# Gate and up projections as seven products of 2x2 blocks, with part sums carried between PSUM banks

### What does this kernel compute?

```python
D_MODEL = 1024; BATCH = 4; SEQ = 4096; D_FF = 2816

def swiglu(h, w_gate, w_up, w_down):
    return (jax.nn.silu(h @ w_gate) * (h @ w_up)) @ w_down

x = x + 0.5 * swiglu(rms_norm(x, norm_ffn1), ffn1_w_gate, ffn1_w_up, ffn1_w_down)
h = rms_norm(x, norm_mix)
v, B, C, u = split(h @ w_in, 4)                        # 512 columns each
y_a = B * causal_depthwise_conv3(C * v)
y_b = scale * groupwise_linear(trailing_mean(u) - u)   # windows 2, 4, 8, 16
x = x + concat(y_a, y_b) @ w_out
x = x + 0.5 * swiglu(rms_norm(x, norm_ffn2), ffn2_w_gate, ffn2_w_up, ffn2_w_down)
return rms_norm(x, norm_final)
```

### What was edited?

With the two token tiles of a pair as rows, the two halves of the 1024 input channels as inner blocks and gate and up as columns, gate and up of a hidden chunk form a 2x2 by 2x2 block product. It is computed with seven block products (4 matmuls each) in place of eight. The scheme is that of Winograd: five differences of blocks of h per pair (`sums`), four sums of weight blocks per slab (`wsums`, VectorE, bf16), and sums of the products, which are built by letting a product go on in the bank of an earlier one and by copying a bank to another before its chain divides. In the first group slabs 0 and 1 of each FFN stay direct. The second group is cut into two tiles of 516, each of two parts of 258, which form two pairs. The working buffers of the mixer and the weight sums share one region; the ring has four slots; w_in alternates between the two tiles; the second group's last tile is loaded a second time, early, for its first norm.

```diff
-WIDTHS = (512, 512, 512, 264, 256)
-GROUPS = ((0, 1), (2, 3, 4))
+GROUPS = ((512, 512), (516, 516))
...
-NSLOT = 6
+NSLOT = 4
...
-NSILU = 3
+NSILU = 4
+NT = 3
+WSUM_ENG = 'dve'
+BANK_A = (0, 1)
+BANK_E = (2, 3)
+BANK_BC = (4, 5, 6)
...
+            def sums(self, late=0.0):
+                q, qr, x, xr = self.quarter, self.quarter_reg, self.extra, self.extra_reg
+                self.op = {"a11": (q(0, 0), qr(0, 0)), "a22": (q(1, 1), qr(1, 1))}
...
+                sub("s4", x(2), xr(2), q(1, 0), qr(1, 0), q(0, 0), qr(0, 0))
+                sub("s1", x(0), xr(0), q(1, 1), qr(1, 1), q(0, 0), qr(0, 0))
+                sub("s2", x(1), xr(1), q(0, 1), qr(0, 1), q(0, 0), qr(0, 0))
+                sub("s5", q(1, 0), qr(1, 0), q(1, 0), qr(1, 0), q(1, 1), qr(1, 1))
+                sub("s3", q(0, 1), qr(0, 1), q(0, 1), qr(0, 1), q(1, 1), qr(1, 1))
+        def wsums(k, s):
...
+            def op(o, oreg, x, xreg, y, yreg, alu):
+                S.add(WSUM_ENG, lambda e: e.tensor_tensor(out=o, in0=x, in1=y, op=alu), reads=xreg + yreg, writes=oreg,
+                      name="wsum", cost=ns_wsum(1024), late=1500.0)
+            t = [(tsum(b, i), tsum_reg(b, i)) for i in range(3)]
+            q = [(quarter(i), rreg(i)) for i in range(4)]
+            op(*t[0], *q[0], *q[2], ALU.add)
+            op(*t[1], *t[0], *q[1], ALU.subtract)
+            op(*t[2], *q[3], *t[1], ALU.subtract)
+            op(*q[0], *q[0], *q[1], ALU.subtract)
+            return {"t1": t[0], "t2": t[1], "t3": t[2], "t4": q[0], "b12": q[1], "b21": q[2], "b22": q[3]}
+        OFFS = (("p4", -1), ("p1", 0), ("p2", 4), ("p7", 5), ("p3", 8), ("p5", 9), ("p6", 17))
+        def strassen(k, items, hooks={}):
+            events = sorted((7 * n + off, p, n) for n in range(len(items)) for p, off in OFFS)
...
+                if p == "p1":
+                    st["b"] = BANK_BC[nxt("bc", 3)]
+                    B = st["b"]
+                    go(A, "t1", "a11", True)
+                    seeded(B)
+                    copy(banks[B][:, 0:W], banks[A][:, 0:W], ("ps", B), A)
+                elif p == "p4":
+                    go(E, "b12", "s4", True)
+                    i = st["e4"] = nxt("e4", 2)
+                    copy(e4[:, i, 0:W], banks[E][:, 0:W], ("e4", i), E)
+                elif p == "p2":
+                    go(A, "t2", "s1", False)
+                    S.add("dve", lambda e, i=st["e4"], A=A, E=E, W=W: e.tensor_tensor(out=banks[E][:, 0:W], in0=e4[:, i, 0:W],
+                                                                     in1=banks[A][:, 0:W], op=ALU.add),
+                          reads=[("e4", st["e4"]), ("ps", A)], writes=[("ps", E)], name="dsum", cost=ns_dve(W))
+                elif p == "p7":
+                    go(st["b"], "b21", "s2", False)
+                    st["sl"] = do_silu(pr.l, st["b"])
+                elif p == "p3":
+                    go(A, "t3", "a22", False)
+                    st["c"] = BANK_BC[nxt("bc", 3)]
+                    C = st["c"]
+                    seeded(C)
+                    S.add("dve", lambda e, i=st["e4"], A=A, W=W: e.tensor_tensor(out=c22[:, i, 0:W], in0=e4[:, i, 0:W],
+                                                                               in1=banks[A][:, 0:W], op=ALU.add),
+                          reads=[("e4", st["e4"]), ("ps", A), ("c22", st["e4"])], writes=[("c22", st["e4"]), ("psx", A)], name="c22", cost=ns_dve(W))
+                    copy(banks[C][:, 0:W], banks[A][:, 0:W], ("ps", C), A, [("psx", A)])
+                elif p == "p5":
+                    go(E, "t4", "s5", False)
+                    do_hmul(pr.r, f, do_silu(pr.r, E), c22[:, st["e4"], 0:W], ("c22", st["e4"]))
+                else:
+                    go(st["c"], "b22", "s3", False)
+                    do_hmul(pr.l, f, st["sl"], banks[st["c"]][:, 0:W], ("ps", st["c"]))
...
-        gateup(1, [A, B], 2, begin=2)
+        AB = Pair(A, B, 0)
+        PC, PD = Pair(*C.parts, 0), Pair(*Dt.parts, 258)
+        AB.sums()
+        strassen(1, [(s, fi, AB) for s in range(2, 11) for fi in range(2)])
...
-        gateup(2, [A, B], 3)
+        ND = 2
+        for t in (A, B):
+            for s in range(ND):
+                direct(2, s, [t], 1 if s == 0 else 0)
...
+        AB.sums()
+        strassen(2, [(s, fi, AB) for s in range(ND, 11) for fi in range(2)])
...
-        gateup(1, [C, Dt, E], 5, hooks={1: lambda: initial_norm(Dt, step=300.0), 2: lambda: initial_norm(E, step=300.0)})
+        def second(skew):
+            out = [(s, fi, p) for p in (PC, PD) for s in range(skew) for fi in range(2)]
+            return out + [(s, fi, p) for s in range(skew, 11) for p in (PC, PD) for fi in range(2)]
+
+        strassen(1, second(2))
...
-        gateup(2, [C, Dt, E], 3)
...
+        strassen(2, second(2))
```

More of the change, by code:

```diff
@@ L297, in plan, with cells, __init__, part @@
                     op.sigidx = n
[L299 to L306, removed]
-        return t
[L309 to L319, removed]
+def cells(edges, lo, hi):
+    assert lo in edges and hi in edges, (edges, lo, hi)
+    return [e for e in edges if lo <= e < hi]
+class Unit:
+    def __init__(self, i, name, tok0, w, col, xslot, xcol, parts=1):
+        self.i, self.name, self.tok0, self.W, self.col = i, name, tok0, w, col
+        self.xslot, self.xcol = xslot, xcol
+        self.sq = []
+        self.early = False
+        self.is_first = i == 0 and tok0 == 0
+        self.cells = cells(CEDGES, col, col + w)
+        self.xcells = cells(XEDGES[xslot], xcol, xcol + w)
+        self.lo = 0
+        self.parts = [self]
+        if parts > 1:
+            self.parts = [self.part(f"{name}{k}", k * w // parts, w // parts) for k in range(parts)]
+    def part(self, name, lo, w):
+        t = Unit(self.i, name, self.tok0 + lo, w, self.col + lo, self.xslot, self.xcol + lo)
+        t.lo = lo
+        return t
+def make_units():
+    units, tok0 = [], 0
+    for g, ws in enumerate(GROUPS):
+        col = 0
+        for w in ws:
+            i = len(units)
+            units.append(Unit(i, "ABCD"[i], tok0, w, col, *XHOME[i], parts=-(-w // WMAX)))
+            tok0 += w
+            col += w
+    return units
 def build_program():
@@ L415, in acc_reg @@
         def acc_reg(t):
[L416 removed]
+            return [("acc", p) for p in t.cells]
         def hregs(t):
@@ L462, in mm_one, with product, emit @@
                 reads=reads, writes=[("ps", bank)], name=name + "1", cost=ns_pe(W))
+        def product(bank, W, pairs, reads, fresh, name):
+            n = len(pairs)
+            if fresh:
+                bank_w[bank] = W
+            assert bank_w[bank] >= W
+            def emit(pe, bank=bank, W=W, pairs=pairs):
+                ins = None
+                for i, (l, r) in enumerate(pairs):
+                    ins = pe.matmul(banks[bank][:, 0:W], lhsT=l, rhs=r, start=(fresh and i == 0), stop=(i == n - 1),
+                                    skip_group_check=True)
+                return ins
+            S.add("pe", emit, reads=reads, writes=[("ps", bank)], name=name, cost=n * ns_pe(W))
         def norm_accum(t, c, short=False):
@@ L503, in norm_finish @@
[L503 to L509, removed]
+            for u in t.parts:
+                W = u.W
+                bank = float_bank()
+                bank_w[bank] = W
+                n = len(t.sums)
+                lo = u.lo if u is not t else 0
+                for k, (r, reg) in enumerate(t.sums):
+                    S.add("pe", lambda pe, bank=bank, r=r, k=k, n=n, W=W, lo=lo: pe.matmul(
+                        banks[bank][:, 0:W], lhsT=ones[:, :], rhs=r(lo, lo + W), start=(k == 0), stop=(k == n - 1)),
+                        reads=[reg, ("ones",)], writes=[("ps", bank)], name="ss", cost=ns_pe(W), floating=True)
+                norm_ln(t, u, bank)
@@ new lines, in norm_finish, with norm_ln @@
+            norm_apply(t, gi, final, late, step, paired)
+        def norm_ln(t, u, bank):
+            last = u is t.parts[-1]
+            before = [] if u is t.parts[0] else rstd_reg(t.parts[0])
+            S.add("act", lambda e, u=u, bank=bank: e.activation(out=rstd_ap(u), in_=banks[bank][:, 0:u.W], func=AF.Ln,
+                                                                bias=epsb[:, 0:1], scale=1.0),
+                  reads=[("ps", bank), ("eps",)] + before, writes=rstd_reg(u), name="ln" if last else "lnp",
+                  cost=ns_act(u.W), table="ln")
@@ L574, in gu_work @@
                 fi += take
[L576 to L591, removed]
@@ L595, in down @@
+        def down(k, units, after, tail=None):
             for half in range(2):
-                for t in tiles:
-                    W = t.W
+                for t in units:
                     for d in range(4 * half, 4 * half + 4):
[L599 to L607, removed]
+                        for u in t.parts:
+                            W = u.W
+                            slot = get_slab(("dn", k, d))
+                            bank = next_bank()
```

(58 more changed lines are left out.)

406 lines of the change are left out of this document (268 added, 138 removed).

### What does the profiler show before the change?

How to read it: one execution, slowest core, us unless ns; L and a number is a source line. 1 busy time by engine, 2 the same in 40 slices (tenths; PEclk the granted TensorE clock), 3 DMA queues, 4 the chain that set the end, 5 groups by cost and what they waited for, 6 DMA issues and landing times.

```text
span 1125.8 us, 17450 instructions; the slowest of 8 cores (1122.7 to 1125.8 us)
## 1 busy us (share of the span) xinstructions
PE 1102.1 (98%) x6368; PEld 621.5 (55%) x6368; DVE 413.0 (37%) x808; ACT 312.4 (28%) x645; POOL 51.5 (5%) x101
## 2 busy tenths in 40 slices
PE   5999999999999999999999999999999999999997
PEld 2644444444444444444446766576576576666656
DVE  3411211248774112232445222223877722222225
ACT  4411111124533114111225212112455421112123
POOL 1100000000000000000000000000000000000000
PEclk9999999999999999999999999999999999999999
DMA  9984221742762645226492862225709617322124
GB/s 184 172 156 82 52 52 27 117 77 46 115 110 38 112 77 134 55 40 112 75 208 108 128 111 53 52 33 86 122 1 145 119 31 121 64 52 53 27 52 152
DMA packets 25060, 99.95 MB, mean 89 GB/s; under 512 B 2832, under 2 KB 9104, under 8 KB 18832
## 3 DMA queue, kind: packets, MB, share of 16 engines
q0 software_dynamic: 13968, 81.93, 42.7%
q1 hardware_dynamic: 10320, 16.36, 4.5%
q10 hardware_dynamic: 688, 0.54, 0.1%
HBM read 172.32 MB, written 8.42 MB: 161 GB/s over the span
## 4 chain that ended last, share of the span: by engine, by line
PE 96%; DMA 2%; DVE 1%; ACT 1%; issue 0%; SPq 0%; DVEq 0%; ACTq 0%; POOLq 0%
PE ps L452 88%; PE ps L460 8%; DMA xs<-xT 1%; DMA ring<-wst 1%; DVE hb L524 0%; PE ps L500 0%; DVE xs L518 0%; DVE xs L736 0%; ACT silu L544 0%; ACT rstd L507 0%; ACT rstd L510 0%; ACT sq L474 0%; SPq L769 0%; DVE hid L547 0%; DVEq L849 0%
## 5 line engine op out<-in xcount | busy, mean ns | idle before, releaser
L452 PE MATMUL ps<-hb,ring 128*128 128x512 bf16 (+2 forms) x3800 | 659.6, 335 | 0.0
L452 PEld LDWEIGHTS ps<-hb,ring 128*128 128x128 bf16 x3800 | 371.8, 98 | 281.5
L452 PE MATMUL ps<-hid,ring 128*128 128x512 bf16 (+2 forms) x1864 | 337.8, 343 | 1.4 <-DVE xs L736 1.4
L547 DVE TENSOR_TENSOR hid<-silu,ps 128x512 bf16<-128x512 f32 (+2 forms) x224 | 128.1, 575 | 415.1 <-PE ps L452 383.5
L452 PEld LDWEIGHTS ps<-hid,ring 128*128 128x128 bf16 x1864 | 182.3, 98 | 154.4 <-issue 1.7
L544 ACT ACTIVATE silu<-ps 128x512 f32<-128x512 f32 (+2 forms) x224 | 113.0, 507 | 432.8 <-PE ps L452 396.5
L474 ACT ACTIVATE sq<-xs 128x512 bf16<-128x512 f32 (+2 forms) x151 | 77.1, 527 | 279.8 <-DVE xs L604 236.9
L604 DVE SCALAR_TENSOR_TENSOR xs<-ps,xs 128x512 f32<-128x512 f32 (+2 forms) x80 | 46.9, 586 | 164.1 <-PE ps L452 160.5
L433 POOL DMA_DIRECT2D ring<-wst x96 | 50.8, 533 | 1022.5 <-PE ps L452 814.3
L524 DVE SCALAR_TENSOR_TENSOR hb<-xs,gains_sb,rstd 128x512 bf16<-128x512 f32 (+2 forms) x128 | 69.4, 614 | 29.4 <-ACT rstd L510 29.4
L460 PE MATMUL ps<-hb,ring 128*128 128x512 bf16 (+2 forms) x424 | 74.7, 327 | 2.7 <-DMA ring<-wst 2.0
(11 more groups left out here) (45 smaller groups left out, 197.0 us busy)
## 6 DMA issues: line engine op xcount, KB each, us to landing
ring<-wst POOLq DMA_DIRECT2D x48, 1024.0 KB, 13.1
ring<-wst POOLq DMA_DIRECT2D x32, 704.0 KB, 6.4
ring<-wst POOLq DMA_DIRECT2D x8, 768.0 KB, 10.2
outT<-xs SPq DMA_DIRECT2D x12, 512.0 KB, 7.7
xs<-xT SPq DMA_DIRECT2D x8, 512.0 KB, 9.6
xs<-xT SPq DMA_DIRECT2D x12, 256.0 KB, 6.1
ring<-wst POOLq DMA_DIRECT2D x8, 256.0 KB, 11.3
xs<-xT SPq DMA_DIRECT2D x4, 264.0 KB, 4.6
```

Source lines behind the costliest of these rows:

```text
L452: ins = pe.matmul(banks[bank][:, 0:W], lhsT=l, rhs=r, start=(i == 0), stop=(i == n - 1))
L547: S.add("dve", lambda e, si=si, bu=bu, W=W, t=t, f=f: e.tensor_tensor(out=hid_ap(t, f), in0=silu[:, si, 0:W], in1=banks[bu][:, 0:W], op=AL ...
```

### How long did it take before?

| | |
|---|---|
| Time, median of 3 runs | 1127.31 us (1127.07 to 1133.38) |
| Span of the profiled execution, slowest core | 1125.8 us (cores: 1122.7 to 1125.8) |
| TensorE busy | 1102.1 us, 98% |
| VectorE busy | 413.0 us, 37% |
| ScalarE busy | 312.4 us, 28% |
| Mean granted TensorE clock | 0.997 to 0.998 |
| Share of the chain that ended last | TensorE 96%, DMA 2%, VectorE 1%, ScalarE 1% |

### What did the forecast say?

TensorE was taken to set the time in gate and up. From 1127.3 us, 69.5 were taken off for fewer matmuls, 13 added for narrow items and 10 for slabs at four borders: 1081 us, range 1062 to 1104.

### What happened to the run time?

New time over old: 0.9739, so faster.

The changed kernel takes 1098.91 us (median of 4 runs, 1098.05 to 1099.3) against 1127.46 us for the kernel before in the same session: a ratio of 0.9739, with a 95% interval of 0.9716 to 0.9763. That is 28.6 us less. The mean granted clock of the eight cores is 0.987 to 0.991 in the profiled execution, where it was 0.997 to 0.998. In some executions one die or both show a lower granted clock and the time is longer; all times and comparisons here leave these out, and a time is the median of the others.

What follows compares the result with a forecast made beforehand.

Steps and rivals of the forecast that it cites:

- What bounds the kernel, and what was removed: In gate and up TensorE sets the time; seven products need 28 matmuls where 32 stood, 69.5 us less on the path.
- That tiles of 258 leave the rest unchanged: Tiles of 258 stream the same columns as before, so the rest of TensorE's work was claimed unchanged.
- The handover between banks within three products: In narrow items a bank must be copied or read within 1.3 us; 0.15 us allowed for each of 88, 13 us.
- What the sums cost: Per narrow item of 3.05 us, VectorE's multiplies, PSUM sums and weight sums take 2.5 us, 83%, so the average fits.
- Late slabs at four borders: After down stages first slabs are issued only as last slabs come free; 2 to 3 us at each border, 10 us.
- The two allowances: Added to the forecast: 13 us for 88 narrow items and 10 us for slabs at four borders after down stages.

### Why was the prediction right in its direction and its range, and 18 us too low in its number?

The kernel before was limited by TensorE; the forecast was 1081 us with a range of 1062 to 1104, and the changed kernel took 1098.9 us.

- **What bounds the kernel, and what was removed: right, and shown.** The main cause of the measured outcome is that gate and up need 28 matmuls where they needed 32, at the same pace. The forecast put 496 matmuls at 69.5 us. In the trace the pace of the seven products is 0.216 us a matmul of 512 columns and 0.110 us one of 258, over stretches of 69 to 123 us, as direct products have. With every product computed directly in the same layout the kernel took 1145.1 us, 46 us more than with the scheme: 70 us of matmuls less what the sums and the bank copies cost.

- **That tiles of 258 leave the rest unchanged: wrong, and the largest miss.** The forecast said that they stream the same columns, so that the rest of the work is unchanged. The columns are the same, the time is not: the direct kernel in the changed layout took 1145.1 us where the kernel before took 1127.4 in the same session, 18 us more. The step that failed reads a stage from TensorE's pace alone. On the slowest core of that direct kernel 6.5 of the 18 us lie in the first group's last gate and up stage, where the early load of a later tile starts right behind the load of the tile before, lands after 22 us, and TensorE waits for its sum of squares; 4.6 us lie in the second group's last gate and up stage, where ScalarE loads tables (1.28 us each) back and forth around a norm while finished banks wait for their silu; 2.5 us lie in the last down stage, 1.9 us of it waiting for a slab; and 1.4 us, up to 6 on other cores, lie behind the last matmul. TensorE's own part is small: a down stage that waits for nothing takes 77.8 us where it took 77.3, and as it holds 176 of the second group's 1248 weight blocks, an estimate for the whole group is 3 us. No run takes these apart, and the first does not even belong to the changed kernel: there the early load waits for the weight sums, whose region it shares, starts 25 us later and lands after 5.3 us.

- **The old kernel with narrow tiles loses as much, for another reason.** With nothing changed but four tiles of 258 in its second group it took 1147.0 us against 1127.8, 19 us more. It loses 11.4 us where the second group begins, a stage in which the direct kernel in the changed layout loses 1.7. ScalarE stands there for 7 us until the late x has landed, as it does in the kernel before, but six banks of narrow tiles hold 5.3 us of work where wide ones held 10.4. That this is why TensorE stops is argued from the two timelines, no run changed the number of banks. The changed kernel, which loads its last tile early, does not meet this stop. Another 4 us of these 19 are shown to be rows of 1032 bytes in the last stores: with the rows padded to 1056 bytes the time behind the last matmul went from 12.6 to 8.4 us and the kernel from 1147.0 to 1141.1 us.

- **The handover between banks within three products: no cost where it was put.** The forecast allowed 13 us, 0.15 us for each narrow item, for a sum that stands behind a weight sum. By its own figures such a sum fits, 0.85 + 0.42 = 1.27 us against 1.3. The trace has 852 and 1112 matmuls in a row without a wait. What the copies between banks cost is at the starts of stages: ten waits of TensorE, 12.1 us in all. Leaving out all weight sums, 110 us of VectorE's work, gave back only 3.7 us net: 5.7 us in the second group's first gate and up stage, less 4.6 us that were lost in the first group's last one, where the early load then started too soon.

- **What the sums cost was missed in kind.** They cost at the borders between stages, where the norm of a tile, the differences of its pair and the first weight sums stand in VectorE's one queue ahead of the residual adds that free the banks. VectorE is busy for 19.5 of 20 us at the second group's last such border. Without both kinds of sums the kernel took 1085.4 us, 13.6 us less, and TensorE's idle time fell by 3 to 5 us at each of the two borders. The differences of h are the larger part: the weight sums alone gave 3.7 of the 13.6 us.

- **The clock was not in the sum.** The kernel before ran at the full level until its tail. On the slowest core of the kernel after the granted clock was 0.94 from 840 to 860 us and 0.80 from 860 to 880, together 10 us at 1.2 GHz, which costs 5 us; and the stretch from 540 to 560 us had 0.91, which is 3.6 us at half speed and costs 1.8. Without the sums the two border stretches were at 1.00. The Trainium skill, page "TensorE: Matmul & The Clock Gate", section "What's actually happening", says that a block which watches how busy the array is passes every clock pulse or only half of them; the trace agrees, with its two levels and a fall around the second group's last border on all eight cores. At its first border the clock fell on six cores, and on two, with the same 8 us of idle time in that stage, it did not.

- **Late slabs at four borders: 10 us allowed, 3.6 us seen as TensorE's own waits.** These are on the slowest core. One of them, of 2.6 us, is in the last down stage, which with the lower clock behind it takes 82.2 us on this core and 77.9 on those that did not wait. The direct kernel took 1146.9 us with six slots and 1145.1 with four. But a slab that lands late also holds VectorE, and so the first border of the second group: there a slab that took 12.2 us to land lies on the chain that ended last, with the weight sums behind it. No run has the seven products with six slots, so this share stays open.

From 1127.3 - 69.5 = 1058 us to 1099 us are 41 us. By the differences between runs 18 are the layout and 14 the sums; about 10 are left, with an uncertainty of 3 us or more. In the kernel without the sums TensorE waits 8.6 us for copies between banks, which is near, but that kernel, like the direct one, also lost time in the first group's last gate and up stage to the early load (3.6 and 2.5 us on the median core), which the changed kernel does not. So the three terms are differences between runs and not shares of the changed kernel's time, and what is left is neither isolated nor one thing. The two allowances, 23 us, were wrong one by one but stood in for losses of 41: that the measured time lies in the range owes something to luck.

Two attempts to win some of this back gained nothing. A pitch of 520 columns for the changed kernel's x rows gave 1100.4 us; it left the last stores' rows of 1032 bytes as they were, and the time behind the last matmul stayed at 12.1 us. Moving two slabs of the last gate and up stage back to direct products gave 1098.6 us: w_out became 3.6 us shorter, and 32 more matmuls and a norm in the middle of them took back 1.4 us of it on the median core, with no difference in the time of the kernel.

### What carries over to other kernels?

Saving matmuls pays at the full rate in a steady stretch if the other engines keep up on average, here with VectorE busy for 80 of 122 us; the bill comes at borders, where one in-order engine gets a norm, sums and bank-freeing adds together, or stands for a load that is late. Count what each engine has to do between the last matmul of a stage and the first of the next, and compare it with the work in the PSUM banks (banks x matmuls x time of one), which halves with the tile's width. When two kernels lose the same time, compare them stage by stage before one is taken to explain the other; and when work is left out as a test, look whether something else now starts sooner: here a load that had waited for the region of the weight sums. Before a tile is given an odd width, look at the row length that its loads and stores get.

### What did the runs show of the hardware that was not expected?

- Stores of rows of 1032 bytes are slow: 258 KB issued by ScalarE's queue landed after 5.5 us, 264 KB in rows of 1056 bytes after 2.6 us, 256 KB in rows of 1024 bytes after 2.8 us. The fourteen such stores of SyncE's queue agree, 4.6 us against 2.2 with rows of 1056 bytes. Rows of 2064 bytes showed nothing of it: 516 KB took 4.2 us, and 520 KB in rows of 2080 bytes 4.2 as well. The Trainium skill, page "DMA: Bandwidth & Descriptors", section "How a descriptor splits into AXI transactions", says that a transfer is cut at boundaries of 256 bytes and that one which starts off such a boundary pays for more. The direction agrees; rows of 1056 bytes do not keep that boundary either and were fast, so the rule alone does not explain these numbers.
- A copy from one PSUM bank to another by ScalarE costs no more than one to SBUF: 369 ns against 375 ns at 128x258, 573 against 585 ns at 128x512.
- A matmul chain can be stopped, its bank copied, and the chain gone on with in the same bank at no cost in pace: 852 and 1112 matmuls of 258 columns in a row at 0.110 us each.
